# Six split-weight places in an expert loop instead of four, in-place gating, and a reordered routing stage

**Profiler page.** The page is one execution under the profiler, slowest core; times in us unless marked ns, Lnnn a source line. Parts: engine busy times, 40 slices in busy tenths (PEclk is TensorE's granted clock), DMA queues, the critical chain, the costliest instruction groups (busy, mean ns, idle before and its releaser), DMA issues.

```text
span 1800.5 us, 22358 instructions
## 1 busy us (share of the span) xinstructions
PE 1666.6 (93%) x7739; PEld 1300.8 (72%) x7739; DVE 1342.2 (75%) x1165; ACT 1117.4 (62%) x1030; POOL 391.9 (22%) x503
## 2 busy tenths in 40 slices
PE   6999999999988978899999999999999999999982
PEld 5877768889865666777777777777767767767761
DVE  4445563345333668899999999999999999999992
ACT  4234554234233236678878878888888788788772
POOL 5002231000000137421221221221221221221222
PEclk9999999999999979999999999999999999999996
DMA  9221213234430347899999999999999999999983
GB/s 321 92 94 59 83 60 111 94 105 157 161 101 19 118 166 289 322 378 375 386 405 386 394 403 391 395 398 390 396 395 397 395 396 393 396 393 396 397 342 109
DMA packets 110114, 497.60 MB, mean 276 GB/s; under 512 B 9365, under 2 KB 9434, under 8 KB 77194
## 3 DMA queue, kind: packets, MB, share of 16 engines
q1 hardware_dynamic: 98752, 459.30, 65.2%
q0 software_dynamic: 9824, 32.54, 7.1%
q10 hardware_dynamic: 1482, 5.01, 0.7%
HBM read 476.44 MB, written 20.38 MB: 276 GB/s over the span
## 4 chain that ended last, share of the span: by engine, by line
PE 63%; DVE 15%; issue 10%; ACT 6%; POOL 3%; DMA 2%; SPq 0%; DVEq 0%; ACTq 0%; POOLq 0%
PE ps L2245 17%; DVE wlo L1547 12%; PE ps L2265 8%; PE ps L1793 7%; PE ps L1795 7%; PE ps L1794 7%; ACT whi L1117 4%; PE ps L2192 2%; PE ps L1916 2%; PE ps L1918 2%; PE ps L1920 2%; POOL slot_table L789 1%; PE ps L1943 1%; PE ps L1984 1%; DVE glu L1581 1%
## 5 line engine op out<-in xcount | busy, mean ns | idle before, releaser
L1547 DVE TENSOR_TENSOR wlo<-raw,whi 128x2048 fp32r<-128x2048 f32 x380 | 849.9, 2287 | 66.3 <-ACT whi L1117 66.1
L1117 ACT ACTIVATE whi<-raw 128x2048 fp32r<-128x2048 f32 x380 | 709.9, 1909 | 84.3 <-PE ps L2245 78.0
L1273 DVE TENSOR_TENSOR wlo<-raw,whi 128x2048 fp32r<-128x2048 f32 x52 | 119.8, 2326 | 145.9 <-ACT whi L858 145.9
L2192 PE MATMUL ps<-whi,xhl 128*128 128x512 f32 x480 | 140.6, 415 | 35.5 <-DVE wlo L1547 32.9
L2245 PE MATMUL ps<-whi,xhi 128*128 128x512 f32 x544 | 153.7, 405 | 8.1 <-DVE wlo L1547 7.8
L2245 PE MATMUL ps<-wlo,xhi 128*128 128x512 f32 x544 | 147.0, 392 | 0.0
L2245 PE MATMUL ps<-whi,xlo 128*128 128x512 f32 x544 | 145.8, 390 | 0.0
L2192 PEld LDWEIGHTS ps<-whi,xhl 128*128 128x128 f32 x480 | 84.7, 190 | 80.4 <-DVE wlo L1547 63.3
L858 ACT ACTIVATE whi<-raw 128x2048 fp32r<-128x2048 f32 x52 | 98.1, 1917 | 70.9 <-DVE branch L1424 30.2
L2192 PE MATMUL ps<-wlo,xhl 128*128 128x512 f32 x480 | 131.0, 395 | 0.0
L2245 PEld LDWEIGHTS ps<-whi,xhi 128*128 128x128 f32 x544 | 101.9, 191 | 32.7 <-DVE wlo L1547 10.3
(11 more groups left out here) (384 smaller groups left out, 3000.5 us busy)
## 6 DMA issues: line engine op xcount, KB each, us to landing
raw<-in_w_gu SPq DMA_DIRECT2D x256, 1024.0 KB
raw<-in_w_down SPq DMA_DIRECT2D x128, 1024.0 KB
raw<-in_w_in SPq DMA_DIRECT2D x14, 1024.0 KB
raw<-in_w_gate SPq DMA_DIRECT2D x8, 1024.0 KB
raw<-in_w_xkv SPq DMA_DIRECT2D x8, 1024.0 KB
raw<-in_w_attn_up SPq DMA_DIRECT2D x4, 1024.0 KB
raw<-in_w_out SPq DMA_DIRECT2D x4, 1024.0 KB
raw<-in_w_xq SPq DMA_DIRECT2D x4, 1024.0 KB
```

The costliest lines, as they stand in the source:

```text
L1117: s.activation(whi[:, m % RING, :], raws[m % RAWS], ACT.Copy).then_inc(hi_done, 1)
L1273: v_.tensor_tensor(wlo[:, u % RING, :], raw[:, u % RING, :], whi[:, u % RING, :].bitcast(F32), ALU.subtract).then_inc(lo_done, 1)
L1547: v_.tensor_tensor(wlo[:, m % RING, :], raws[m % RAWS], whi[:, m % RING, :].bitcast(F32), ALU.subtract).then_inc(lo_done, 1)
L2192: mm = t_.matmul(ps[:, n, :], xhl[:, k, :], w[:, slot, n * 512:(n + 1) * 512], start=False, stop=False)
```

**Timings so far.**

- median of 3 runs: 1804.38 us (1802.19 to 1808.33)
- the profiled execution's own time: 1802.19 us
- span of its profile: 1800.5 us
- TensorE busy in the span: 1666.6 us (93%)
- VectorE busy: 1342.2 us (75%)
- ScalarE busy: 1117.4 us (62%)
- GpSimd busy: 391.9 us (22%)
- weight splitting in the expert loop on VectorE (L1547): 380 of 2287 ns, 849.9 us
- the same on ScalarE (L1117): 380 of 1909 ns, 709.9 us

**Task.**

```python
def moe_ffn(h, w_router, b_router, w_gu, b_gu, w_down, b_down):
    logits = (hf @ w_router) + b_router
    top_val, top_idx = lax.top_k(logits, TOP_K)          # 4 of 32 experts
    gates = jax.nn.softmax(top_val, axis=-1)
    ...
    def expert_block(args):
        xb, e = args
        gu = xb @ w_gu[e] + b_gu[e]                      # 1024 x 2048
        x_glu = jnp.minimum(gu[:, :D_FF], SWIGLU_LIMIT)
        x_lin = jnp.clip(gu[:, D_FF:], -SWIGLU_LIMIT, SWIGLU_LIMIT)
        act = x_glu * jax.nn.sigmoid(SWIGLU_ALPHA * x_glu) * (x_lin + 1)
        return act @ w_down[e] + b_down[e]               # 1024 x 1024
    ...
    out = jax.ops.segment_sum(ys * row_gate[:, None], row_token, num_segments=N)
```

**Change tried.** The split pairs get six places: two more `whi` and two more `wlo` tiles. The room comes from computing the sigmoid in the place of `glu` and the gated activation in the place of `lin`, and from tiles that are free by then. ScalarE may now start on a unit when TensorE has used the unit six before it, so its loops and VectorE's run two units further ahead of TensorE. The residual rows are stored when each tile of X is summed, on ScalarE's queue, instead of between the first expert's units. The routing chain is reordered: half of the address arithmetic moves from GpSimd to VectorE, the first row split stands earlier in it, the scatter starts without waiting for the order of the experts (only its second half does), and the load into the sixth raw place waits for the first gather. In the last turns the transposition of the last activation and the weighing of the last-but-one expert's rows come earlier, and the gain of the final norm is loaded there instead of before the experts. `gate_up_light`, `down_light` and `down` index the six places in the same manner as `gate_up`, shown below.

```diff
+DEPTH = 6
...
+        whi4, whi5 = at("whi4", 160, [P, UW], F32R), at("whi5", 128, [P, UW], F32R)
+        wlo4, wlo5 = at("wlo4", 168, [P, UW], F32R), at("wlo5", 120, [P, UW], F32R)
+        his = [whi[:, 0, :], whi[:, 1, :], whi[:, 2, :], whi[:, 3, :], whi4[:, :], whi5[:, :]]
+        los = [wlo[:, 0, :], wlo[:, 1, :], wlo[:, 2, :], wlo[:, 3, :], wlo4[:, :], wlo5[:, :]]
...
         glu = at("glu", 108, [CAP, D])
-        sig = at("sig", 112, [CAP, D])
-        lin = at("lin", 116, [CAP, D])
-        hid = at("hid", 120, [CAP, D])
-        ahi = at("ahi", 124, [P, KT, P], F32R)
+        sig = glu
+        lin = at("lin", 112, [CAP, D])
+        hid = lin
...
-            sp.wait_ge(rl_ps, TT)
+            sp.wait_ge(gathered, 16)
...
-            over_blocks = (T - 1 - SLOTS_L) // CAP + 1
-            pool.wait_ge(blk_ready, 1)
-            step(g.tensor_tensor(pcnt[:, :], counts[:, :], capv[:, :], ALU.subtract))
-            step(g.tensor_scalar(base[:, :], pcnt[:, :], 0.0, None, ALU.is_gt))
-            for j in range(1, over_blocks):
-                step(g.tensor_scalar(ptmp[:, :], pcnt[:, :], float(j * CAP), None, ALU.is_gt))
-                step(g.tensor_tensor(base[:, :], base[:, :], ptmp[:, :], ALU.add))
-            step(g.tensor_copy(extra[0][:, 16:], base[:, :]))
-            for n, back in enumerate((1, 2, 4, 8, 16)):
-                step(g.tensor_tensor(extra[1 - n % 2][:, 16:], extra[n % 2][:, 16:], extra[n % 2][:, 16 - back:16 + E - back],
-                                     ALU.add))
-
             pool.wait_ge(x_turned, 1)
...
-            step(g.tensor_tensor(adj[:, :], extra[1][:, 16:], base[:, :], ALU.subtract))
-            step(g.tensor_tensor(adj[:, :], adj[:, :], blk[:, :], ALU.subtract))
-            step(g.tensor_scalar(ptmp[:, :], capv[:, :], float(-BLOCKS), float(E), ALU.mult, ALU.add))
-            step(g.tensor_tensor(adj[:, :], adj[:, :], ptmp[:, :], ALU.add))
+            pool.wait_ge(cap_ready, 1)
             step(g.tensor_tensor(gap[:, :, :], rank[:, :, :], capv[:, :].unsqueeze(1).broadcast_to([P, TT, E]),
                                  ALU.subtract))
             step(g.tensor_scalar(over[:, :, :], gap[:, :, :], 0.0, None, ALU.is_ge))
-            step(g.tensor_tensor(over[:, :, :], over[:, :, :], adj[:, :].unsqueeze(1).broadcast_to([P, TT, E]), ALU.mult))
-            step(g.tensor_tensor(over[:, :, :], over[:, :, :], blk[:, :].unsqueeze(1).broadcast_to([P, TT, E]), ALU.add))
-            for j in range(1, over_blocks):
+            step(g.tensor_scalar(steps_in[:, :, :], rank[:, :, :], float(BLOCKS), None, ALU.mult))
+            for j in range(1, (T - 1 - SLOTS_L) // CAP + 1):
                 step(g.tensor_scalar(gtmp[:, :, :], gap[:, :, :], float(j * CAP), float(1 - CAP * BLOCKS), ALU.is_ge,
                                      ALU.mult))
-                step(g.tensor_tensor(over[:, :, :], over[:, :, :], gtmp[:, :, :], ALU.add))
-            step(g.tensor_scalar(gtmp[:, :, :], rank[:, :, :], float(BLOCKS), None, ALU.mult))
-            g.tensor_tensor(over[:, :, :], over[:, :, :], gtmp[:, :, :], ALU.add).then_inc(flat_ready, 1)
+                ins = g.tensor_tensor(steps_in[:, :, :], steps_in[:, :, :], gtmp[:, :, :], ALU.add)
+                if j < (T - 1 - SLOTS_L) // CAP:
+                    step(ins)
+            ins.then_inc(flat_part, 1)
 
             pool.wait_ge(first_ready, 3)
             g.tensor_copy(idx_cur[:, :], first_idx[:, 2:3]).then_inc(idx_copied, 1)
...
             pool.wait_ge(table_zeroed, 16)
             pool.wait_ge(dest_ready, 1)
             pool.wait_ge(gate_ready, 1)
...
-            pool.wait_ge(order_ready, 1)
             for n in range(TT * TOPK):
                 if n == TT * TOPK // 2:
+                    pool.wait_ge(order_ready, 1)
                     third_expert = expert_at(2)
                     select(sel_gu, third_expert, sel_gu_ready, gu_biased, 2)
...
+            def store_residual(t):
+
+                act.dma_start(moe_rows[t * P:(t + 1) * P, :], X[:, t, :]).then_inc(rows_filled, 16)
...
+            store_residual(0)
+            store_residual(1)
...
-                act.wait_ge(unit_used, used_value)
-                s.activation(whi[:, m % RING, :], raws[m % RAWS], ACT.Copy).then_inc(hi_done, 1)
+                if used_value is not None:
+
+                    act.wait_ge(unit_used, used_value)
+                s.activation(his[m % DEPTH], raws[m % RAWS], ACT.Copy).then_inc(hi_done, 1)
...
+            act.wait_ge(rows_filled, 16 * (TT + 2))
+            hi(4, moe_landed(4), None)
             x_part(1)
-            for j in range(4, 12):
-                if j == 11:
+            hi(5, moe_landed(5), None)
+            for j in range(6, 14):
+                if j == 12:
 
                     act.wait_ge(unit_used, U + 8)
                     x_part(2)
                     gate(1)
-                hi(j, moe_landed(j), U + j - RING + 1)
-                if j < 4 + TT:
-                    act.dma_start(moe_rows[(j - 4) * P:(j - 3) * P, :], X[:, j - 4, :]).then_inc(rows_filled, 16)
+                hi(j, moe_landed(j), U + j - DEPTH + 1)
 
             def hi_unit(i, j):
-                hi(j + 8, 32 * i + (moe_landed(j + 8) - 32), 12 * i + (MAIN + j - RING + 1))
+                hi(j + 8, 32 * i + (moe_landed(j + 8) - 32), 12 * i + (MAIN + j - DEPTH + 1))
...
             def heavy_after_heavy(i, next_part):
-                for j in range(4, 12):
-                    if j == 7:
+                for j in range(6, 14):
+                    if j == 9:
                         a_part(i + 0)
...
-                for j in range(12, 16):
-                    if last and j == 13:
+                for j in range(14, 16 if last else 18):
+                    if last and j == 15:
                         a_part_light(i + 1)
                     hi_unit(i, j)
-                weigh(i + 0, 12 * i + (MAIN + 12))
+                    if last and j == 15:
+                        weigh(i + 0, 12 * i + (MAIN + 12))
+                if not last:
+                    weigh(i + 0, 12 * i + (MAIN + 12))
 
             def heavy_turn(i):
-                for j in range(4, 12):
...
-                v_.tensor_tensor(wlo[:, m % RING, :], raws[m % RAWS], whi[:, m % RING, :].bitcast(F32),
+                v_.tensor_tensor(los[m % DEPTH], raws[m % RAWS], his[m % DEPTH].bitcast(F32),
                                  ALU.subtract).then_inc(lo_done, 1)
...
+            x_part(1)
 
             link(v_.tensor_scalar(light[:, :], pos[:, :], float(HEAVY), None, ALU.is_ge))
-            link(v_.tensor_scalar(capv[:, :], light[:, :], float(SLOTS_L - CAP), float(CAP), ALU.mult, ALU.add))
+            v_.tensor_scalar(capv[:, :], light[:, :], float(SLOTS_L - CAP), float(CAP), ALU.mult, ALU.add
+                             ).then_inc(cap_ready, 1)
...
+            own = base
+            dve.wait_ge(cap_ready, 1)
+            link(v_.tensor_tensor(counts[:, :], counts[:, :], capv[:, :], ALU.subtract))
+            link(v_.tensor_scalar(own[:, :], counts[:, :], 0.0, None, ALU.is_gt))
+            for j in range(1, (T - 1 - SLOTS_L) // CAP + 1):
+                link(v_.scalar_tensor_tensor(out=own[:, :], in0=counts[:, :], scalar=float(j * CAP), in1=own[:, :],
+                                             op0=ALU.is_gt, op1=ALU.add))
+            link(v_.tensor_copy(extra[0][:, 16:], own[:, :]))
+            cur = 0
...
+            lo(5, U + 6)
+            dve.wait_ge(flat_part, 1)
+            link(v_.tensor_tensor(over[:, :, :], over[:, :, :], adj[:, :].unsqueeze(1).broadcast_to([P, TT, E]),
+                                  ALU.mult))
+            link(v_.tensor_tensor(over[:, :, :], over[:, :, :], blk[:, :].unsqueeze(1).broadcast_to([P, TT, E]),
+                                  ALU.add))
+            link(v_.tensor_tensor(over[:, :, :], over[:, :, :], steps_in[:, :, :], ALU.add))
...
-            dve.wait_ge(top_exp, 1)
-            link(v_.tensor_reduce(esum[:, 0, :], gw, AX.X, ALU.add))
-            link(v_.reciprocal(esum[:, 1, :], esum[:, 0, :]))
-            v_.tensor_tensor(entry[:, :, 1].bitcast(F32).rearrange("p (t k) -> p t k", t=TT), gw,
-                             esum[:, 1, :].unsqueeze(2).broadcast_to([P, TT, TOPK]), ALU.mult).then_inc(gate_ready, 1)
-            dve.wait_ge(blk_ready, 1)
...
-                    slot = k % RING
+                    slot = (at_slot + k) % DEPTH
                     pe.wait_ge(lo_done, first_lo + k)
-                    for a, w in ((xhi, whi), (xhi, wlo), (xlo, whi)):
+                    for a, w in ((xhi, his[slot]), (xhi, los[slot]), (xlo, his[slot])):
                         for n in range(4):
-                            mm = t_.matmul(ps[:, n, :], a[:, k, :], w[:, slot, n * 512:(n + 1) * 512], start=False,
+                            mm = t_.matmul(ps[:, n, :], a[:, k, :], w[:, n * 512:(n + 1) * 512], start=False,
                                            stop=k == KT - 1 and a is xlo)
```

(138 more changed lines are left out.)

**After the run.** The kernel now needs 0.74% less time.

| | before | after |
|---|---|---|
| median | 1805.34 us (1802.19 to 1808.33, 4 runs) | 1791.82 us (1791.24 to 1792.89, 4 runs) |
| ratio | | 0.9926, 95% interval 0.9908 to 0.9944 |
| span of the profile | 1800.5 us | 1789.8 us |

The kernel is faster by 0.74%, some 13.4 us, about half of the 27 us that were forecast. Executions of the kernel before lie some 6 us apart (1802.19 to 1808.33), so a difference of a us or two between two profiles can be chance.

What follows compares the result with a forecast made beforehand. In the steady loop TensorE, VectorE and DMA (share 1.02) were taken as nearly level, with single waits at the edges; 15 (loop) + 8 (table) + 4 (tail) = 27 us off 1804 us gave 1777 us, range 1751 to 1798 us.

Steps and rivals of the forecast that it cites:

- the wait that the change aims at: Steady loop: ScalarE waits 63.4 us for split places; in light experts TensorE waits 32.9 us at matmuls, 63.3 at weight loads.
- The step that reckoned nothing from computing sigmoid and activation in place: Gating: computing sigmoid and activation in place saves nothing itself, since the same instructions run.
- The loop's term: Steady loop: two more places save about 15 us, because the DMA queues never fall idle.
- a ceiling near 40 us: Loop's 940 us: idle shares of TensorE, 23 to 39 us, and VectorE, 51 us, cap the gain near 40 us.
- The rival that the prediction named: DMA share 1.02 is a true ceiling, loop gives nothing; residual stores crowd first gather: about 1811 us; slower, chance 0.08.
- The table's term: Routing: scatter starts without the experts' order and the address chain is shorter, so the slot table comes earlier: 8 us.
- The tail's wait: Last turn: TensorE waits 7.2 us for weighed rows while ScalarE splits the last units; splitting those earlier saves 4 us.

**Why the prediction was half right.**

The clamp is VectorE's first instruction in the gating of an expert, and its start serves as a milestone; two experts, a heavy and a light one, make a pair.

The main cause of the measured outcome: two more places did free the loop of what had held it, ScalarE's wait for a place and TensorE's for a low half, but only 0.43 us a pair below lies the next limit, the rate at which weights arrive. A pair of experts went from 67.13 to 66.70 us at 397 GB/s and a DMA share of 1.02. In a second execution, of the same loop behind a routing stage in which VectorE waits, a pair took 66.77 us. With a quarter of the weight bytes left out, the same kernel with six places took 64.52 us a pair and 1758.71 us in all, 33 us less; the kernel with four places took 67.05 us and 1802.44 us, ratio 0.9987 (0.9969 to 1.0004). The arrival of weights is what the six places run into, and it is not what the four places waited for.

**The direction was right, and so was the wait that the change aims at.** The forecast said that TensorE runs dry in light experts because ScalarE must wait for one of four places, and that two more would end it. TensorE's weight loads waited 63.3 us for low halves before and 2.6 us after. The step that reckoned nothing from computing sigmoid and activation in place was not tested by itself; the clamps and the gating stay at 1.21 and 1.22 us each, before and after.

**The loop's term was mis-sized: 15 us forecast, 5.6 us measured.** The idle shares of TensorE and VectorE were read as a ceiling near 40 us, and the full DMA queues as a reason to take under half of it. The ceiling from idle shares is right for the engines: with a quarter of the bytes left out the change is worth 67.05 - 64.52 = 2.5 us a pair, 33 us over the 13 pairs between the fifth and the thirty-first clamp. The step that failed is the 15 us taken in spite of the full queues: the share stayed at 1.02, the rate read 391 to 399 GB/s in the stretches of the loop before and 394 to 399 GB/s after, and a pair can end no sooner than its weights arrive. The rival that the prediction named, a true ceiling under which the loop gives nothing, was nearly right on that half. Its other half, that the earlier stores of the residual rows crowd the first gather, did not come: the first expert's rows were split at 661.5 us instead of 666.8, and its clamp started 5.8 us earlier. Its 1811 us do not follow from its own terms, 5 us of stores against a shorter chain that the prediction counts at 8 us. The Trainium skill, "DMA: Bandwidth & Descriptors", section "Measured (HBM→SBUF, 128 partitions, SWDGE, issued from GpSimd)", has 425 GB/s for one transfer of 16 MB and 341 GB/s for one of 1 MB, on one core alone. The 397 GB/s of this loop, 1 MB transfers several at a time with gathers between them, lies between the two.

**The table's term failed: 8 us forecast, 0.2 us measured.** The wait for the experts' order did go, and the scatter of the slot table started 11.0 us earlier. The step that failed took the scatter's own length for fixed. GpSimd stalled while VectorE ran wide subtractions from two SBUF tensors without a pause: one small copy amid the scatters took 29.36 us, as long as VectorE's run of 13 subtractions lasted, and the table was in use at 746.50 us against 746.72. ScalarE's first weighing of an expert's rows, which needs the table, began at 748.71 us against 748.93, after a wait of 13.4 us instead of 9.7. With VectorE held back until the scatter had landed, in the changed kernel otherwise as it was, the same copy took 0.26 us and the table was read back at 709.4 us instead of 744.5; the kernel took 1792.46 us in its one run, as TensorE then waited 9.7 us for a low half that the idle VectorE made late. The kernel before had the stall too, one scatter of 14.52 us; it could have been read there, beside VectorE's rows. Up to the fifth clamp, behind the routing stage, the kernel had gained 3.3 us in all. By the Trainium skill, "SBUF — State Buffer", section "Who interferes with whom", VectorE and GpSimd share a pair of SBUF ports as an exclusive lock, and a VectorE instruction with two SBUF inputs contends with a GpSimd instruction that reads SBUF. The trace agrees that the copy stalled beside such instructions, 29.36 against 0.26 us, but it stalled for the whole run of them and not for one; that it was a lock on a port and nothing else between the two engines, no run here shows.

**The tail's wait went as forecast, but under half of the term reached the end: 4 us forecast, 1.8 us measured.** From the last clamp to the last weighed rows the time fell from 27.0 to 21.5 us, 5.5 us less, since TensorE waits 1.4 us instead of 7.2 for the rows weighed before it. Part was lost around it: the turn between the last two clamps took 34.5 us instead of 32.4, and in it ScalarE waited four times, 0.3 to 1.2 us each, for the last units to land; the final add and read-back gave up 1.7 us more. That neither loss is chance, no run here shows.

**What stays open.** The account of the two profiles adds up (3.3 us up to the fifth clamp, 5.6 in the loop, 2.0 lost in the last turn, 5.5 gained in the tail, 1.7 lost at the end: 10.7 us), but which part of the routing change gave the first 3.3 us was not tried: the earlier first gather, the two units that need no freed place, or the order of the arithmetic. What the table would be worth without the stall and without an idle VectorE was not tried either. The parts of the change were not run one by one, so the two places are told from the rest of the loop's changes by the waits alone. And whether weights arrive no faster for the queues' own rate or for the six raw places they are loaded into was not separated: SyncE waited 652 us of the loop's 867 for VectorE to free such a place.

**What to carry to other kernels.**

When three resources are level, find the next limit before pricing the removal of the present one: here a DMA share of 1.02 in every stretch of the loop, with 4.3 us of waits for landing weights in all, was a limit 0.6% away (67.13 to 66.70 us a pair), and leaving out a quarter of the bytes in both kernels showed it. A wait that appears after a change need not be lost time: TensorE's new wait of 34 us for ScalarE's copy of the low rows shrank when that copy was put one unit earlier, and the kernel took 1792.65 us against 1791.82. Before moving GpSimd's work earlier, look at what VectorE does at the new time; here a copy of 0.26 us, beside an unbroken run of two-input VectorE instructions, took as long as the run, 29.36 us.

**What the hardware showed unexpectedly.**

The DMA queues were as full with four places (share 1.02) as with six, yet with four a quarter fewer bytes changed the pair by 0.08 us, and with six by 2.2 us: a full share alone did not say that the loop waits for DMA. GpSimd's stalled copy was not let in between two VectorE instructions, nor beside the 0.94 us instruction with one PSUM and one SBUF input inside the run of subtractions; it ended 0.2 us after the clamp, which has no SBUF input, had begun. In the steady loop the copy into the light experts' `sel_dn_l` took 2.17 us on average before and 5.11 us after; that this is the same effect in small was not tested.
